# Turning both branches of the small attention units in one step

## The diff under test

For units with one or two key tiles (the last four of each eight) `turn` of the even unit turns both branches, beside one another in banks 4 and 5, when the probabilities of both are scaled, and `turn` of the odd unit does nothing. `turned` of the even unit copies both branches with one instruction on each engine, into two places of `prT`, and that of the odd unit does nothing. The counts of the semaphores rise by two at once.

```diff
@@ -571,6 +571,15 @@
 
             o = (2 * g + br) * SIDE + u * P
             return prT[:, o:o + (u + 1) * PITCH].rearrange("p (k q) -> p k q", q=PITCH)[:, :, 0:P]
+
+        def turned_together(i):
+
+            return int(i % 8 >= 4)
+
+        def turned_pair(g, u):
+
+            return prT[:, 0:4 * SIDE].rearrange("p (s q) -> p s q", q=SIDE)[:, 2 * g:2 * g + 2, u * P:u * P + (u + 1) * PITCH].rearrange(
+                "p b (k q) -> p b k q", q=PITCH)[:, :, :, 0:P]
 
         def turned_queries(g, br, kt):
 
@@ -1506,16 +1515,21 @@
                 def turn(i):
 
                     u = unit(i)[2]
-                    pe.wait_ge(pa_sc, UNITS * l + i + 1)
+                    both = turned_together(i)
+                    if i % 2 and both:
+                        return
+                    pe.wait_ge(pa_sc, UNITS * l + i + 1 + both)
                     if i == 0:
                         pe.wait_ge(c_hid, nth(c_hid, 3 * (10 * l + 9) + 1))
                     else:
                         pe.wait_ge(pa_ta, UNITS * l + i)
                         pe.wait_ge(pa_td, UNITS * l + i)
-                    for g in range(2):
-                        for kt in range(u + 1):
-                            last = nc.tensor.transpose(ps[:, 4 + g, kt * P:(kt + 1) * P], probs(i, g)[:, kt, :], ident)
-                    last.then_inc(pa_t, 1)
+                    for br in range(1 + both):
+                        for g in range(2):
+                            for kt in range(u + 1):
+                                o = (br * (u + 1) + kt) * P
+                                last = nc.tensor.transpose(ps[:, 4 + g, o:o + P], probs(i + br, g)[:, kt, :], ident)
+                    last.then_inc(pa_t, 1 + both)
 
                 def compressed_first(i):
 
@@ -2342,6 +2356,12 @@
                 def turned(i):
 
                     u, br = unit(i)[2:]
+                    if turned_together(i):
+                        if i % 2 == 0:
+                            act.wait_ge(pa_t, UNITS * l + i + 2)
+                            act.activation(turned_pair(0, u), ps[:, 4, 0:2 * P * (u + 1)].rearrange("p (b k q) -> p b k q", b=2, q=P), ACT.Copy
+                                           ).then_inc(pa_ta, 2)
+                        return
                     act.wait_ge(pa_t, UNITS * l + i + 1)
                     act.activation(turned_keys(0, br, u), ps[:, 4, 0:P * (u + 1)].rearrange("p (k q) -> p k q", q=P), ACT.Copy
                                    ).then_inc(pa_ta, 1)
@@ -3313,6 +3333,12 @@
                 def turned(i):
 
                     u, br = unit(i)[2:]
+                    if turned_together(i):
+                        if i % 2 == 0:
+                            dve.wait_ge(pa_t, UNITS * l + i + 2)
+                            dve.tensor_copy(turned_pair(1, u), ps[:, 5, 0:2 * P * (u + 1)].rearrange("p (b k q) -> p b k q", b=2, q=P)
+                                            ).then_inc(pa_td, 2)
+                        return
                     dve.wait_ge(pa_t, UNITS * l + i + 1)
                     dve.tensor_copy(turned_keys(1, br, u), ps[:, 5, 0:P * (u + 1)].rearrange("p (k q) -> p k q", q=P)
                                     ).then_inc(pa_td, 1)
```

## What the kernel has to compute

```python
def _masked_probs(s, mask):
    s = jnp.where(mask, s.astype(jnp.float32), NEG_INF)
    m = jnp.max(s, axis=-1, keepdims=True)
    e = jnp.where(mask, jnp.exp(s - m), 0.0)
    return e / jnp.maximum(jnp.sum(e, axis=-1, keepdims=True), 1e-30)
...
    s_s = jnp.einsum('bqgrd,bgqkd->bqgrk', q, kg) * scale
    p_s = _masked_probs(s_s, mask_s[:, :, :, None, :])
    o_s = jnp.einsum('bqgrk,bgqkd->bqgrd', p_s.astype(vg.dtype), vg)
    s_w = jnp.einsum('bqgrd,bkgd->bqgrk', q, k_win) * scale
    p_w = _masked_probs(s_w, mask_w)
    o_w = jnp.einsum('bqgrk,bkgd->bqgrd', p_w.astype(v_win.dtype), v_win)
    return gates[..., 0:1] * o_c + gates[..., 1:2] * o_s + gates[..., 2:3] * o_w
```

## The kernel as it stood

| what | value |
| --- | --- |
| median of 3 runs | 2193.37 us |
| profiled execution, its own time | 2197.44 us |
| its span | 2195.6 us |
| TensorE (PE) busy | 2148.9 us, 98%, 17635 matmuls |
| VectorE (DVE) busy | 1462.7 us, 67%, 3017 instructions |
| ScalarE (ACT) busy | 1016.9 us, 46%, 1970 instructions |
| GpSimd (POOL) busy | 220.9 us, 10%, 365 instructions |
| chain of waits that ended last | PE 79%, DVE 9%, DMA 3% |
| turning matmuls, L1517, in that chain | 2% |
| granted TensorE clock | 0.998 of full speed |

### Its profile

How to read it: one execution, slowest core, us unless ns; L and a number is a source line. 1 busy time by engine, 2 the same in 40 slices (tenths; PEclk the granted TensorE clock), 3 DMA queues, 4 the chain that set the end, 5 groups by cost and what they waited for, 6 DMA issues and landing times.

```text
span 2195.6 us, 46237 instructions
## 1 busy us (share of the span) xinstructions
PE 2148.9 (98%) x17635; PEld 1948.5 (89%) x17635; DVE 1462.7 (67%) x3017; ACT 1016.9 (46%) x1970; POOL 220.9 (10%) x365
## 2 busy tenths in 40 slices
PE   8999999999999999999999999999999999999998
PEld 8999999999999655589999999999999995555998
DVE  5878655447787777664578876645577867777544
ACT  5333333435564566532343333335356546666233
POOL 0000000000000234400010000000000003333000
PEclk9999999999999999999999999999999999999999
DMA  6655567663224487763265554867442246779531
GB/s 234 188 158 156 148 173 191 158 192 135 101 97 78 85 136 131 151 209 104 83 189 163 168 154 117 226 159 192 112 158 90 86 115 90 123 117 228 167 97 42
DMA packets 405572, 312.70 MB, mean 142 GB/s; under 512 B 224313, under 2 KB 376313, under 8 KB 404072
## 3 DMA queue, kind: packets, MB, share of 16 engines
q1 hardware_dynamic: 399784, 268.70, 48.2%
q0 software_dynamic: 5568, 41.05, 5.2%
HBM read 282.80 MB, written 77.09 MB: 164 GB/s over the span
## 4 chain that ended last, share of the span: by engine, by line
PE 79%; DVE 9%; DMA 3%; SPq 2%; ACT 2%; DVEq 2%; issue 2%; POOL 1%; ACTq 0%
PE ps L1065 28%; PE ps L1051 10%; PE ps L1344 7%; PE ps L1265 6%; PE ps L1365 4%; PE ps L1290 2%; PE ps L1517 2%; PE ps L1548 2%; PE ps L1486 2%; PE ps L1823 2%; PE ps L1636 2%; DMA w_raw<-in_w_in 2%; PE ps L1310 1%; PE ps L1259 1%; PE ps L1644 1%
## 5 line engine op out<-in xcount | busy, mean ns | idle before, releaser
L462 DVE TENSOR_TENSOR wL<-w_raw,wH 128x2048 fp32r<-128x2048 f32 (+1 forms) x75 | 172.4, 2298 | 112.0 <-ACT wH L456 107.3
L1065 PE MATMUL ps<-hH,wH 128*128 128x272 f32 x1088 | 226.1, 289 | 2.7 <-DVE wL L462 2.5
L1065 PE MATMUL ps<-hH,wL 128*128 128x272 f32 x1088 | 226.2, 289 | 0.0
L1065 PE MATMUL ps<-hL,wH 128*128 128x272 f32 x1088 | 225.0, 288 | 0.0
L503 ACT ACTIVATE wpH<-w_raw 128x512 fp32r<-128x512 f32 x168 | 101.9, 623 | 159.7 <-DMA w_raw<-in_w_in 90.5
L1065 PEld LDWEIGHTS ps<-hH,wH 128*128 128x128 f32 x1088 | 171.3, 189 | 4.7 <-DVE wL L462 4.4
L1065 PEld LDWEIGHTS ps<-hH,wL 128*128 128x128 f32 x1088 | 171.0, 189 | 0.0
L1065 PEld LDWEIGHTS ps<-hL,wH 128*128 128x128 f32 x1088 | 170.6, 188 | 0.0
L456 ACT ACTIVATE wH<-w_raw 128x2048 fp32r<-128x2048 f32 (+1 forms) x76 | 145.7, 1917 | 19.8 <-DMA w_raw<-in_w_in 10.5
L993 POOL TENSOR_SCALAR pr<-pr,inv,zg 128x512 f32<-128x512 f32 (+2 forms) x192 | 118.2, 625 | 324.0 <-DVE inv L3311 324.0
L1344 PE MATMUL ps<-chH,w1H 128*128 128x256 f32 x512 | 148.1, 289 | 0.0
(11 more groups left out here) (459 smaller groups left out, 5986.7 us busy)
## 6 DMA issues: line engine op xcount, KB each, us to landing
w_raw<-in_w_in SPq DMA_DIRECT2D x59, 1024.0 KB
rows_keep<-in_cache_kv SPq DMA_DIRECT2D x256, 128.0 KB, 3.3
craw<-rows_keep SPq DMA_DIRECT2D x32, 1024.0 KB, 7.0
w_raw<-in_w_in SPq DMA_DIRECT2D x64, 256.0 KB
k_sel<-in_cache_kv SPq DMA_DIRECT2D x128, 128.0 KB, 4.8
v_sel<-in_cache_kv SPq DMA_DIRECT2D x128, 128.0 KB
out_new_win_sample<-in_state_win POOLq DMA_DIRECT2D x16, 1016.0 KB, 5.3
w_raw<-in_w_out_a SPq DMA_DIRECT2D x8, 1024.0 KB
```

The costliest lines, as they stand in the source:

```text
L462: dve.tensor_tensor(block_part(wL, b), block_part(w_raw, b), block_part(wH, b).bitcast(F32), ALU.subtract).then_inc(w_lo, 1)
L1065: last = nc.tensor.matmul(ps[:, bank + hf, 0:HALF], st, x[:, k, hf * HALF:(hf + 1) * HALF], start=k == 0 and w is wH and x is xH, stop=k = ...
```

## A guess before measuring

The prediction took attention as bound by TensorE, nearly always busy, in a closed loop where stalls aren't made up. A loss of 1.3 us a group, 16 times (+21 us), less perhaps 1 us, gave 2213 us, range 2194 to 2229.

## Measured

Run time went up by 1.9%.

The kernel after the change takes 2235.77 us (median of 4 runs, 2231.62 to 2245.92) against 2194.17 us before (4 runs): the ratio is 1.0194, with a 95% interval of 1.0175 to 1.0213. It is slower by 41.6 us. The profiled execution took 2231.62 us with a span of 2229.8 us, 34.2 us more than the span before.

A forecast was written before the change was run, and what follows sets the result against it.

The forecast's parts named there:

- TensorE's first stall: Attention, last four units of each eight: joint turn ahead of the outputs waits for both units' scaling, stalling TensorE about 0.9 us.
- The loop carries it on: Attention: joint copy starts near 877.3 instead of 875.83, inverses and maxima come about 1.5 us later, waiting scores stall again.
- 1.3 us a group, 16 times: Attention: loss reckoned for each group of eight units, over 8 groups and 2 layers, +21 us in all.
- The gain: Copying engines: 512-column copy 0.69 us against twice 0.42, some 0.3 us a group, plus copy waits; perhaps 1 us counted.
- The strongest other side: Attention: scaling runs ahead, stall vanishes, copies and half the copy waits saved, about 2180 us; faster by over 0.3%: 0.13.

## Afterwards

### Why the prediction had the direction right and the size wrong

The kernel was forecast at 2213 us, about 20 us slower, with a range of 2194 to 2229 us, and took 2235.77 us, 41.6 us slower. The main cause of the loss is the wait that the joint turn adds: TensorE may not turn the first unit of a pair before GpSimd has scaled the second. With that wait alone put into the kernel before, and units still turned and copied one at a time, the kernel took 2226.02 us against 2193.55, 32.5 us more, and it is read best from the groups of eight units, eight to a layer: a plain group was longer by 1.44 us and one with outputs of the sample sequences by 2.13 us, 83% of the 1.73 and 2.56 us that the whole change adds. (The 32.5 us also hold one last group that grew by 11.8 us, with TensorE idle for 4.47 us and no other engine named.)

- **TensorE's first stall.** It was forecast that the joint turn of the two-tile pair stands ahead of outputs that had filled the scaling, and stalls for about 0.9 us. It stalled for 0.87 us. This step held.
- **The loop carries it on.** It was forecast that copy, inverses and maxima come late and the scores stall again. They did, by 0.38 us, and VectorE's wait before the copy grew from 0.51 to 1.96 us. When the joint turn was moved behind the outputs, the wait before it vanished in a plain group and 1.39 us stood before the scores instead; such a group was still 1.37 us longer than before. So it is a loop over four engines, not one idle moment of TensorE. The step held in kind; its size did not.
- **The term that failed: 1.3 us a group, 16 times.** This is where the forecast missed. Three plain groups of each layer lost 1.73 to 1.75 us, and three with sample outputs mostly 2.56 us (in layer 1 two of these lost 4.15 and 4.16, at a lower clock). The last groups lost 2.51 and 5.79 us and the first one 0.65 us (layer 1). The fourteen groups behind the first of each layer lost 37.4 us, where the term allowed 18.2. In a plain group the three stalls of TensorE are 0.87, 0.38 and 0.38 us, 1.63 in all: the 0.9 us of the first leave 0.4 us of the term for the other two, which took 0.76. In a group with sample outputs the stalls are 1.20, 0.38 and 1.24 us; the third is so long because 0.78 us of sample work on VectorE stand between the late copy and the inverses that the next scaling needs. The forecast took one plain group for all 16.
- **What was left out: the clock.** No term stood for it. The runs after had a mean granted clock of 0.989 to 0.994, those before 0.996 to 0.999. A fall to the lower level (1.2 GHz) in an otherwise like group made it 1.6 us longer (36.49 against 34.89 us). Within the changed kernel the time went with the clock: 2231.62 us at 0.994, 2245.92 us at 0.989. In the last groups, where TensorE was idle for 1.34 to 2.50 us at a stretch, the clock fell too: once in layer 0 and twice in layer 1. In layer 1 it was 0.93, 0.93 and 0.86 of full speed in three stretches of 25 us.
- **How it adds up.** In the profiled execution the attention of layer 0 ended 15.3 us later than before, that of layer 1 added 21.9 us, and between the two the kernel made up 3.2 us; what made it up was not tried apart. With 0.2 us behind them that is the 34.2 us by which the span grew. The medians differ by 41.6 us because the profiled execution after was 4.1 us below its median and the one before 3.3 us above its own.
- **The gain.** It was forecast that a copy of 512 columns saves about 0.15 us against two of 256 and that little of this counts. The copies took 0.69 us against twice 0.42, as forecast. The Trainium skill, "VectorE: DVE Perf Modes", section "The TRN2 errata", has a fixed part of 120 cycles at 0.96 GHz in a VectorE instruction that reads PSUM, beside a part that goes with the columns; by this one copy instead of two saves an estimated 0.125 us. The trace is near it, with 0.15 us. But with the joint copy alone, each unit turned at its old place, none of the twelve groups compared was shorter: the six plain ones were unchanged to 0.02 us, and the six with sample outputs were 1.01 us longer, since the outputs of the first unit wait for the copy of both (0.93 us in one row). The wait of the outputs for ScalarE's copy did fall in the whole change, from 8.6 to 4.9 us in layer 0.
- **The strongest other side,** that scaling runs far enough ahead for the stall to vanish, did not come about: 0.87 us stand before the joint turn in a plain group and 1.20 us in one with sample outputs, and the weight loads of the turns wait 28.4 us for scaling in layer 0, where they waited 12.4 us before.

What stays open: how much of the 41.6 us is the lower clock is put down from records and not from a run that held the clock, and so is the split of the last groups' loss between longer loop, clock and TensorE's idle times of up to 2.18 us with nothing named. Where the change was made in the last group alone it cost 6.6 us, and in all groups but the last 33.6 us, so there is no large part that only the combination brings.

### What to carry to other kernels

Joining two steps of a pipeline into one instruction also joins their waits: the joint step starts when the later input is ready, and its result is there for nobody earlier. Before joining, lay the loop out in time (who scales, turns, copies, frees) for each kind of stretch that it runs through, with the side work that stands in the same queues, and price the instruction saved (0.15 us here) against the overlap given up (0.87 us here, and 0.38 us twice more as the loop carried it on). Where the time of a kernel hangs on the granted clock, compare variants by the length of one like stretch, which agreed to 0.01 us here for most like groups of one execution where the clock held (18.86 and 18.87 us; 34.88 and 34.89 us), before reading the medians.

### What the runs showed of the hardware

TensorE's clock fell in an attention stage in which no idle time was longer than 2.5 us: the changed kernel shows idle times of 1.73 and 2.50 us that ended at 945.4 and 951.4 us, and a clock of 1.00 from 945 to 950 and of 0.72 from 950 to 956 us. The kernel before had 1.00 throughout the last group, with TensorE busy for 3.7 of 5 us. The same idle times did not always bring a fall: with 1.20 or 1.21, 0.38 and 1.24 us in a group the clock stayed at 1.00 in layer 0 and fell to 0.50 in layer 1, just behind the third of them:

```profile
2024.00:2026.00 2.00, 2.00 (x7) 0.69 (x5) 0.84 (x5) 1.71 (x6) 0.99 (x2) 0.50 0.30 25
```

The kernel before had a fall as well, to 0.66 from 740 to 745 us, behind idle times of at most 0.92 us.

TensorE can stand idle with no other engine named, and the traces point to its own instructions. It was idle for 4.90 us with the joint copy alone, for 4.10 us with the change in all but the last group, for 4.47 us with the wait alone and for 2.18 us in the changed kernel. Each time this was in a run of matmuls of one kind in the last group, and a packet of 0.02 MB of an instruction queue moved in the 5 us before it went on; in the first three it moved while TensorE stood. The view doesn't name the engine that the packet is for. That TensorE waited for it is inferred, and the kernel before had such packets beside as full a load of data without such a stop. The Trainium skill, "Runtime: NRT & Kernel Launch", section "Instruction fetch mechanics", says that an engine's instructions are refilled in blocks of 16 KiB through a DMA queue and that this is mostly hidden. The size agrees with the packet of 0.02 MB; if the packet is the cause, hidden it was not, beside data that filled the DMA engines (113.5% of their time by the profile).
